# A two-layer diffusion backbone on 8 cores: loads in order of need, rope rows in several places, the second modulation amid the outputs, row squares on arrival, dependent units set further apart

## The chip, the cores and the metric

The kernel runs on the 8 cores of one Trainium2 chip, each with its own share of the data and no exchange between them. The metric is the device time of the slowest core, in microseconds (us). A core has five instruction streams: PE (TensorE; its weight loads are listed as PEld), DVE (VectorE), ACT (ScalarE), POOL (GpSimd) and SP (SyncE, which here only issues transfers). Each runs its own list in order, and they wait for each other on semaphores. POOL also issues transfers, above all those that turn float32 weights into bf16.

## The reference

Two layers over context tokens (16 sequences of 256) and over latent tokens (4 sequences of 2048), D = 1024. Each layer:

```
shift, scl, gate = split(silu(c) @ w_ada + b_ada)
xn   = rmsnorm(x, norm_g) * (1 + scl) + shift
q, k, v, z_a, h_c, b_c, c_c, z_c, u_p, z_p = split(xn @ w_in)     # 2816 columns
q, k = rmsnorm per head of 64, latent tokens also rotary (2-D); 8 query heads, 2 key heads
attn = softmax(q k^T / 8) v * silu(z_a)       # latent: own 2048 keys and 256 cached ones
conv = b_c * conv3(c_c * h_c) * silu(z_c)     # along the sequence
pool = (window means of u_p, widths 2 4 8 16, minus u_p) @ w_pool * silu(z_p)
x    = x + gate * (concat(attn, conv, pool) @ w_out)
```

After the second layer comes a last rmsnorm. The context keys and values of both layers are outputs too.

## The kernel before

A core holds one latent sequence of 2048 rows in SBUF as `xb`, of which it owns one half, and two context sequences. Work goes in groups of 512 rows. `P0` and `P1` are the context group in layers 0 and 1; `K0[i]` the four groups whose keys layer 0 makes, `S0[i]` the same four groups as queries, `K1[i]` and the two groups `S1[i]` of the own half in layer 1.

The order of work is written out by hand. `PROGRAM` is a list of pairs: an attention (or None) and a list of units. Every engine walks the same list and does its part of each unit. Beside a sample attention of 72 items (one item: two score matmuls, an exponential of 128x1024 on ACT, eight value matmuls) `spread` deals the units out over the items by the numbers in `COST`; a ("by", n) in the list says by which item the units ahead must be through. Units: Y scales rows by their root into `ybf`, N transposes and modulates them into `xn`, KV keys and values, Q and Z queries and gates of 128 rows, H the halo columns for convolution and pooling, f one of twelve feature blocks of 128 columns (u1, zp1, h0, ...), PO the small pooled matmul, O an output tile, MA half a piece of the modulation (1024x512 of `w_ada`), MT its transposition into columns, KC/QC the rotation of keys/queries, KT/QT their transposition, RL the load of the rope rows, RM their product with the gain, S the squares of a group's rows, XH the halo rows, AT the transposition of attended columns, W1 to W3 weight loads, CK the cached keys.

What matters for the order:

- SP's list starts with the modulation pieces of layer 0 (2 MB each, through eight buffers in `wo`, each half waiting for PE's use of the half before) and the four row groups of `xs` (2 MB each), alternating. W3 on POOL loads the other 10.5 MB of `w_in` (float32) and waits for a modulation piece.
- The rope rows of all groups share one tile `rp`; `rope_load` of a group waits until the last rotation of the group before is done.
- In an attention the PSUM banks for other work are two, taken in turn; a unit's first matmul waits until the bank's last reader is done. Outside an attention they are eight.
- POOL makes the root for each query's norm (`head_rstd`), one product of each rotation, and the pooling window of u1 (`window`). DVE makes the rest of the rotation and waits for POOL's product inside it.
- `late_stats` squares the rows of a layer-1 group when its Y unit comes, into `ybf`, so only when that tile is free.
- P0's residual rows `xr` lie in `R1`, the tile that `ybf` also lies in.

## Time and profile before

| | |
|---|---|
| time, median of 3 runs | 1300.56 us (1300.29 to 1305.06) |
| profiled execution: time, span of the slowest core | 1305.61 us, 1304.0 us |
| spans of the 8 cores | 1290.5 to 1304.0 us |
| mean granted clock of PE, slowest core | 0.872 of 2.4 GHz |
| exponentials of P0's attention start at | 210.5 us |
| of the four sample attentions of layer 0 | 287.0, 422.4, 550.8, 680.1 us |
| of P1's attention | 949.4 us |
| of the two sample attentions of layer 1 | 1051.8, 1182.5 us |

The trace is that of one execution on core 6, in microseconds from the first instruction. The busy time of an engine is the time in which it works, not waits; the chain of the page gives PE 47% of the span, DVE 15%, DMA 11%, ACT 10%. The granted clock is the share of PE's full clock; PE runs at one of two levels, 1.2 or 2.4 GHz, and a stretch's number is the mean over it.

### The profile page before, as it was taken

The numbers are of one execution on the slowest core, as the hardware profiler recorded it, in microseconds if no ns is written. First come the engines' busy times: TensorE is split into PE (matmuls) and PEld (weight loads), VectorE is DVE, ScalarE is ACT, GpSimd is POOL, SyncE is SP. The second block draws the span as 40 slices with busy tenths as digits, with TensorE's granted clock in tenths as the row PEclk, the third lists the DMA queues.
The fourth block names the chain that finished last, engine by engine and source line by source line (L and its number), as shares of the span: only waits on it lengthen the run. The fifth ranks groups of instructions, "written<-read, shape, count | busy, mean of one in ns | idle before, by whom it ended". The sixth has DMA issues, their size and how long they took to land.

```text
span 1304.0 us, 20960 instructions; the slowest of 8 cores (1290.5 to 1304.0 us)
## 1 busy us (share of the span) xinstructions
PE 978.6 (75%) x7996; PEld 494.8 (38%) x7996; DVE 527.9 (40%) x955; ACT 635.0 (49%) x800; POOL 353.1 (27%) x405
## 2 busy tenths in 40 slices
PE   3564786787898978897889684758845798789775
PEld 0143433334444444444444133543432344344432
DVE  0053674562453335424532011453754743543303
ACT  1144323125675667666766134770241166567881
POOL 1124331433240224032403001234404433312204
PEclk8777898888898889988999876788977898899997
DMA  9994108313000000000004992203100002000101
GB/s 253 297 235 79 33 1 119 28 33 121 2 9 1 1 2 9 1 2 2 13 10 102 213 222 25 82 25 59 39 2 9 9 1 82 2 1 4 63 1 65
DMA packets 41059, 73.49 MB, mean 56 GB/s; under 512 B 8896, under 2 KB 17344, under 8 KB 40960
## 3 DMA queue, kind: packets, MB, share of 16 engines
q1 hardware_dynamic: 27360, 52.07, 13.5%
q0 software_dynamic: 13600, 20.09, 10.4%
q8 instruction: 64, 1.05, 0.3%
q14 instruction: 35, 0.29, 0.1%
HBM read 78.85 MB, written 9.45 MB: 68 GB/s over the span
## 4 chain that ended last, share of the span: by engine, by line
PE 47%; DVE 15%; DMA 11%; ACT 10%; issue 8%; POOL 5%; SPq 1%; DVEq 1%; POOLq 0%; ACTq 0%
PE pp L562 10%; PE pp L599 9%; PE pp L665 7%; PE pp L692 6%; ACT pt L891 6%; PE pp L514 5%; DMA R<-w_ada 4%; DMA wo<-w_ada 4%; PE pp L448 2%; DMA rp<-rows 2%; DVE R L943 2%; POOL rs L1336 2%; PE pp L491 2%; PE pp L535 1%; DVE R L1144 1%
## 5 line engine op out<-in xcount | busy, mean ns | idle before, releaser
L891 ACT ACTIVATE pt<-pp 128x1024 bf16<-128x1024 f32 x448 | 451.9, 1024 | 285.3 <-PE pp L665 249.9
L562 PE MATMUL pp<-xn,wi 128*128 128x512 bf16 x768 | 203.9, 402 | 10.0 <-DVE R L1098 3.6
L692 PEld LDWEIGHTS pp<-V,pt 128*128 128x128 bf16 x2368 | 116.5, 102 | 88.1 <-issue 23.0
L692 PE MATMUL pp<-V,pt 128*128 128x65 bf16 x2368 | 128.7, 200 | 10.8 <-ACT pt L891 6.9
L1412 POOL TENSOR_TENSOR xb<-R,xb 128x512 f32<-128x512 f32 x56 | 70.9, 1267 | 185.5 <-DVE R L1165 185.5
L665 PE MATMUL pp<-qg,KT 64*128 64x512 bf16 x576 | 118.0, 408 | 0.3 <-DVE R L1124 0.2
L562 PEld LDWEIGHTS pp<-xn,wi 128*128 128x128 bf16 x768 | 68.2, 102 | 106.6 <-issue 37.5
L1165 DVE TENSOR_TENSOR R<-pp,gbc 128x512 f32<-128x512 f32 x64 | 44.0, 691 | 131.3 <-PE pp L599 129.8
L514 PE MATMUL pp<-wi,xn 128*128 128x512 bf16 x256 | 83.6, 464 | 13.8 <-DVE qg L1063 13.8
L599 PE MATMUL pp<-wo,mix 128*128 128x512 bf16 x256 | 76.1, 405 | 9.9 <-DVE mix L1156 9.9
L468 PE MATMUL pp<-identb,R 128*128 128x128 bf16 x480 | 45.1, 255 | 49.3 <-DVE R L943 40.0
L1329 POOL TENSOR_SCALAR ss<-ss 128x8 f32<-128x8 f32 x42 | 13.4, 319 | 243.3 <-DVE ss L983 243.1
L692 PE MATMUL pp<-xb,pt 128*128 128x65 bf16 x1152 | 61.9, 198 | 18.9 <-ACT pt L891 14.3
L599 PE MATMUL pp<-wo,mixf 128*128 128x512 bf16 x256 | 75.5, 397 | 0.0
L1405 POOL TENSOR_TENSOR mixf<-R 128x512 bf16<-128x512 f32 (+1 forms) x16 | 18.5, 1154 | 209.2 <-DVE R L1128 209.2
L692 PEld LDWEIGHTS pp<-xb,pt 128*128 128x128 bf16 x1152 | 52.4, 100 | 57.6 <-ACT pt L891 36.7
L1336 POOL TENSOR_TENSOR rs<-ss,half 128x8 f32<-128x8 f32 x42 | 71.9, 1712 | 8.7 <-POOL ss L1329 8.4
L535 PE MATMUL pp<-wi,xn 128*128 128x512 bf16 x256 | 67.1, 391 | 6.8 <-DVE R L1020 6.8
L491 PE MATMUL pp<-wi,xn 128*128 128x256 bf16 x320 | 52.0, 328 | 22.6 <-ACT xn L770 12.9
L448 PE MATMUL pp<-wo,scs 128*32 128x512 f32 x96 | 39.6, 793 | 38.9 <-DMA wo<-w_ada 28.0
L770 ACT ACTIVATE xn<-pp,mdc,gsc_s 128x512 bf16<-128x512 bf16 x60 | 43.0, 777 | 48.2 <-PE pp L468 47.8
L921 DVE COPY R<-pp 128x512 f32<-128x512 f32 x12 | 8.3, 692 | 128.6 <-PE pp L448 128.6
(157 smaller groups left out, 1277.7 us busy)
## 6 DMA issues: line engine op xcount, KB each, us to landing
wo<-w_ada SPq DMA_DIRECT2D x48, 256.0 KB, 10.6
xb<-xs SPq DMA_DIRECT2D x4, 2048.0 KB, 18.2
wi<-w_in POOLq DMA_DIRECT2D x2, 3072.0 KB, 58.0
qg<-w_ada SPq DMA_DIRECT2D x24, 256.0 KB, 7.1
R<-w_ada SPq DMA_DIRECT2D x24, 256.0 KB, 8.6
wi<-w_in POOLq DMA_DIRECT2D x4, 1024.0 KB, 27.1
ys<-xb SPq DMA_DIRECT2D x8, 512.0 KB, 2.6
rp<-rows POOLq DMA_DIRECT2D x14, 256.0 KB, 3.3
```

Source lines behind the costliest of these rows:

```text
L448: mm = first(e.matmul(banks[b][32 * g:32 * g + 32, :], lhsT=scs32[:, k, :], rhs=wpiece(l, k), start=(kk == 0), stop=(kk == 1), skip_group_ ...
L468: tr = first(e.transpose(bankb[b][:, kk * 512 + i * 128:kk * 512 + (i + 1) * 128], ybf[:, i, (2 * kp + kk) * 128:(2 * kp + kk + 1) * 128], ...
L491: mm = first(e.matmul(banks[b][:, ti * 256:(ti + 1) * 256], lhsT=xn[:, k, i * 128:(i + 1) * 128], rhs=wi[:, k, KO:KO + 256], start=(k == 0 ...
L514: mm = first(e.matmul(banks[b], lhsT=xn[:, k, i * 128:(i + 1) * 128], rhs=wi[:, k, QO:QO + 512], start=(k == 0), stop=(k == 7)))
L535: mm = first(e.matmul(banks[b], lhsT=xn[:, k, i * 128:(i + 1) * 128], rhs=wi[:, k, ZAO:ZAO + 512], start=(k == 0), stop=(k == 7)))
L562: mm = first(e.matmul(banks[b], lhsT=wi[:, k, FEATS[name]:FEATS[name] + 128], rhs=xn[:, k, :], start=(k == 0), stop=(k == 7)))
L599: mm = first(e.matmul(banks[b], lhsT=(mix[:, k, :] if k < 4 else feats(t, k - 4))[:, i * 128:(i + 1) * 128], rhs=wo[:, k, nn * 512:(nn + 1 ...
L665: mm = e.matmul(banks[st + ab], lhsT=KT[64 * ab:64 * ab + 64, kt * 128:(kt + 1) * 128], rhs=q[64 * ab:64 * ab + 64, j, :], start=True, sto ...
L692: mm = e.matmul(banks[4 + ab][:, 66 * i:66 * i + 65], lhsT=pt[:, idx % NPT, ab * 512 + i * 128:ab * 512 + (i + 1) * 128], rhs=V[:, vt, ab, ...
L891: e.activation(out=pt[:, idx % NPT, :], in_=pp[:, st * 512:(st + 2) * 512], func=AF.Exp, scale=0.125)._wait_ge(*at("st", a, idx)).then_inc ...
L1336: e.tensor_tensor(out=rs[:, s, :], in0=ss[:, s, :], in1=half[:], op=ALU.pow).then_inc(*up("pool_rs", *key))
L1412: e.tensor_tensor(out=x, in0=R3[:, m % 2, :], in1=x, op=ALU.add)._wait_ge(*at("dve_om", t, i, nn)).then_inc(*up("pool_acc", t, i, nn))
```

## The change

- **Loads.** SP issues pieces 0 and 1, row group 0, pieces 2 and 3, then row groups 1 to 3. W3 stands ahead of the second S and waits for piece 3's first half. Piece 4 waits for the gate weights.
- **Rope rows** lie in halves of `mixf` (`rope(t)`), two groups' at the start, the others loaded one or more groups ahead; `rope_free` and `rope_read` hold the waits. `rp` is gone.
- **Modulation of layer 1** runs through `R2` instead of `R3`, so it can stand between output units: two pieces amid them, the rest behind. Layer 0's pieces 4 and 5 move behind P0's attention.
- **Squares** of K1[1], K1[2], P1 and K1[3] are taken by S units ahead of their Y.
- **Order of units** (`proj_units`): first query and gate before the halo; rotations and transpositions later; both convolution halves ahead of the pooled matmul. Part of the next group's units goes into P0's and P1's attention. `keys_values_whole` (KX) makes a group's keys outside an attention as one unit over k, starting with the first pair of `xn`.
- P0's residual rows move to `qg[:, 0]`.

```diff
-COST = {"MA": 4, "MT": 3, ...
+COST = {"MA": 5, "MT": 5, ...
-def next_rope(t):
-def key_end(t):
-def key_phase(groups, behind, early=()):
+def key_phase(groups, behind, early=(), whole=False):
-        u += [("Y", after), ("KV", t, 0), ("KV", t, 1)] + (key_end(groups[i - 1]) if i else [])
+        u += [("Y", after)] + ([("KX", t)] if whole else []) + [("KV", t, 0), ("KV", t, 1)] + ([("KT", groups[i - 1])] if i else [])
         u += [("S", x) for x in early[i:i + 1]] + norm_units(after)[1:] + [("RM", t), ("KC", t)]
+        u += [("RL", x) for x in list(groups)[i + 1:i + 2] if i]
 def proj_units(t, keys=()):
-    u = [("XH", t), ("H", t)] if s else []
-    u += [("Q", t, 0)] + list(keys) + [("Q", t, 1)] + ([("RM", t)] if s else []) + [("QC", t, 0), ("Z", t, 0), ("QC", t, 1), ("Z", t, 1)]
-    u += [("QT", t, 0), ("Q", t, 2), ("Z", t, 2), ("QT", t, 1), ("Q", t, 3), ("QC", t, 2), ("Z", t, 3), ("QC", t, 3)]
-    u += (next_rope(t) if s else []) + [("f", t, "u1"), ("QT", t, 2), ("f", t, "zp1"), ("QT", t, 3)]
-    u += [("f", t, x) for x in ("u0", "zp0", "h0", "c0")] + [("PO", t, 1)]
-    u += [("f", t, x) for x in ("zc0", "b0")] + [("PO", t, 0)] + [("f", t, x) for x in ("h1", "c1", "zc1", "b1")]
+    u = [("XH", t)] if s else []
+    u += [("Q", t, 0), ("Z", t, 0)] + ([("H", t), ("RM", t)] if s else []) + [("Q", t, 1)] + list(keys)
+    u += [("QC", t, 0), ("Z", t, 1), ("Z", t, 2), ("QC", t, 1), ("QT", t, 0), ("Q", t, 2), ("Z", t, 3), ("QT", t, 1), ("Q", t, 3)]
+    u += [("QC", t, 2), ("f", t, "u1"), ("QC", t, 3), ("f", t, "zp1"), ("QT", t, 2)]
+    u += [("f", t, "u0"), ("QT", t, 3)] + [("f", t, x) for x in ("zp0", "h0", "c0", "h1", "c1")] + [("PO", t, 1)]
+    u += [("f", t, x) for x in ("zc0", "b0")] + [("PO", t, 0)] + [("f", t, x) for x in ("zc1", "b1")]
+def mixed_units(out, mod):
+    return out[0:2] + mod[0:2] + out[2:5] + mod[2:5] + out[5:8]
 PROGRAM = [
...
-    (P0, norm_units(S0[0])),
-    (None, [("AT", P0, 3)] + proj_units(S0[0])),
+    (P0, norm_units(S0[0]) + proj_units(S0[0])[0:4]),
+    (None, mod_units(0, (4, 5)) + [("AT", P0, 3)] + proj_units(S0[0])[4:]),
...
-    (S0[3], [("W1",), ("AT", S0[2], 3)] + out_units(S0[2]) + [("by", 20)] + mod_units(1, range(6)) + [("W3", 1), ("by", 44)]
-     + norm_units(K1[0]) + [("CK", 1)] + key_phase(K1[0:3], P1) + key_end(K1[2])),
+    (S0[3], [("W1",), ("AT", S0[2], 3)] + mixed_units(out_units(S0[2]), mod_units(1, range(6))) + [("RL", K1[0]), ("RL", K1[1]), ("by", 20)]
+     + mod_units(1, range(6))[5:] + [("W3", 1), ("by", 42)]
+     + norm_units(K1[0]) + [("S", K1[1]), ("CK", 1)] + key_phase(K1[0:3], P1, (K1[2], P1))),
...
-    (P1, norm_units(K1[3])),
+    (P1, norm_units(K1[3]) + [("KV", K1[3], 0), ("KV", K1[3], 1)]),
...
-        rp = T("rp", [128, 4, 128], F32)
-        xr = R1[:].bitcast(F32).rearrange("p (i c) -> p i c", i=2)
+        xr = qg[:, 0].rearrange("p a b -> p (a b)").bitcast(F32).rearrange("p (i c) -> p i c", i=2)
+        strips = [R3, R2[:, 0:2048].bitcast(F32).rearrange("p (s c) -> p s c", s=2)]
...
+            def keys_values_whole(t):
+                b = [take((t, "kv", i2), ("dve_kb", t, i2)) for i2 in range(2)]
+                for k in range(8):
+                    if k % 2 == 0:
+                        e.wait_ge(*at("dve_xn" if k // 2 % 2 else "act_xn", t, k // 2))
+                    for i in range(4):
+                        mm = first(e.matmul(banks[b[i // 2]][:, (i % 2) * 256:(i % 2 + 1) * 256], lhsT=xn[:, k, i * 128:(i + 1) * 128],
...
                     window(e, t, 1, "pool_w", ("act_u", t, 1), (ub1, wc1, wd1), nseg, L)
+                    wait(("pool_w", t, 5))
...
-                        wait(("pe_ma", 0, 2, 1))
+                        wait(("pe_ma", 0, 3, 0))
```

The first place is SP's queue at the start of the program: cst_s the constants, wo the buffers of the modulation pieces (eight transfers a piece), xb the row groups. Before:

```order
L1541 DMA cst_s<-cst 128x64
L1536 DMA wo<-w_ada 128x512 x8
L1503 DMA xb<-xs 128x4x1024
L1544 DMA bcol_s<-bcol 128x48
L1536 DMA wo<-w_ada 128x512 x8
L1503 DMA xb<-xs 128x4x1024
L1536 DMA wo<-w_ada 128x512 x8
L1503 DMA xb<-xs 128x4x1024
L1536 DMA wo<-w_ada 128x512 x8
L1503 DMA xb<-xs 128x4x1024
L1503 DMA qg<-xp 128x4x1024
```

And in the changed kernel:

```order
L1588 DMA cst_s<-cst 128x64
L1583 DMA wo<-w_ada 128x512 x16
L1550 DMA xb<-xs 128x4x1024
L1592 DMA bcol_s<-bcol 128x48
L1583 DMA wo<-w_ada 128x512 x16
L1550 DMA xb<-xs 128x4x1024 x3
L1550 DMA qg<-xp 128x4x1024
```

One row group instead of three now stands ahead of the fourth piece, and three groups stand behind it.

The second place is POOL in the projection of S0[1], beside the attention of S0[0]: the products of the rotations write R from R and rp (or mixf), L1329 and L1336 (L1378 and L1385) are the roots, L1278 to L1305 (L1327 to L1354) the pooling window of u1. Before:

```order
L1356 TENSOR_TENSOR rp<-rp,gtab_s 128x512
L1375 TENSOR_TENSOR R<-R,rp 128x512 x2
L1329 TENSOR_SCALAR ss<-ss 128x8
L1336 TENSOR_TENSOR rs<-ss,half 128x8
L1329 TENSOR_SCALAR ss<-ss 128x8
L1336 TENSOR_TENSOR rs<-ss,half 128x8
L1375 TENSOR_TENSOR R<-R,rp 128x512 x2
L1350 DMA rp<-rows 128x4x128
L1278 TENSOR_SCALAR R<-uph,cst_s 128x8
L1279 TENSOR_SCALAR R<-uph,cst_s 128x8
L1286 TENSOR_TENSOR R<-R 128x527
```

And now:

```order
L1385 TENSOR_TENSOR rs<-ss,half 128x8
L1420 TENSOR_TENSOR R<-R,mixf 128x512
L1327 TENSOR_SCALAR R<-uph,cst_s 128x8
L1328 TENSOR_SCALAR R<-uph,cst_s 128x8
L1335 TENSOR_TENSOR R<-R 128x527
L1338 TENSOR_TENSOR R<-R 128x525
L1342 TENSOR_TENSOR R<-R 128x521
L1344 TENSOR_TENSOR R<-R 64x513
L1354 TENSOR_TENSOR R<-R,ptab_s 64x8 x4
L1420 TENSOR_TENSOR R<-R,mixf 128x512
L1451 TENSOR_TENSOR mixf<-R 128x512 x2
```

The product for query 3 stood ahead of the window together with that of query 2, and now stands behind it.

The third place is PE amid the output units of the attention of S0[3]: wo with mix or mixf is an output tile, scs a modulation half piece, V with pt and KT the attention's own. Before, the last output matmuls and the first modulation:

```order
L599 MATMUL pp<-wo,mixf 128x512 x2
L692 MATMUL pp<-V,pt 128x65 x8
L665 MATMUL pp<-qg,KT 128x512 x2
L448 MATMUL pp<-qg,scs 32x512 x4
L692 MATMUL pp<-V,pt 128x65 x8
L665 MATMUL pp<-qg,KT 128x512 x2
L586 MATMUL pp<-identb,att 128x128 x4
L448 MATMUL pp<-R,scs 32x512 x4
```

And now, after the second of the eight output units:

```order
L638 MATMUL pp<-wo,mixf 128x512 x2
L469 MATMUL pp<-qg,scs 32x512 x4
L733 MATMUL pp<-V,pt 128x65 x8
L706 MATMUL pp<-qg,KT 128x512 x2
L469 MATMUL pp<-R,scs 32x512 x4
L733 MATMUL pp<-V,pt 128x65 x8
L706 MATMUL pp<-qg,KT 128x512 x2
L638 MATMUL pp<-wo,mix 128x512 x2
```

The first modulation piece now stands ahead of six of the output units.

## Rows read from the trace of the kernel before

**Rows 1.** The page: the span, and each engine's busy time, share and instructions.

```profile
span 1304.0 us, 20960 instructions; the slowest of 8 cores (1290.5 to 1304.0 us)
...
PE 978.6 (75%) x7996; PEld 494.8 (38%) x7996; DVE 527.9 (40%) x955; ACT 635.0 (49%) x800; POOL 353.1 (27%) x405
```

**Rows 2.** Stretches: length, PE, PEld, DVE, ACT, POOL busy, clock, DMA share, GB/s.

```profile
69.80:146.10 76.30, 40.10 (x339) 33.24 (x340) 40.82 (x80) 34.38 (x67) 28.22 (x36) 0.75 0.59 121
...
422.40:550.80 128.40, 109.66 (x1060) 56.77 (x1058) 54.06 (x98) 83.84 (x93) 33.55 (x37) 0.93 0.01 3
...
680.10:871.00 190.90, 139.08 (x1161) 69.58 (x1158) 47.78 (x93) 103.50 (x135) 35.84 (x42) 0.85 0.52 114
```

**Rows 3.** Time order, 0 to 70 us, SP, POOL, PE: start, length, instruction, wait.

```profile
45.87 4.72 SPq L1536 DMA_DIRECT2D wo<-w_ada  x8
...
48.42 2.74 POOL L1422 DMA_DIRECT2D wi<-w_in  x3 [1.79 <-PE pp L448]
...
66.31 1.02 PE L448 MATMUL pp<-wo,scs 128*32 128x512 f32 x2 [0.72 <-DMA wo<-w_ada]
```

**Rows 4.** DMA issues of 20 to 60 us: count, KB each, us to landing.

```profile
wi<-w_in POOLq DMA_DIRECT2D x1, 3072.0 KB, 61.4
```

**Rows 5.** Time order, layer 0's keys, 99 to 152 us, POOL, DVE, PE.

```profile
99.90 0.86 POOL L1350 DMA_DIRECT2D rp<-rows  x1
...
114.84 1.26 POOL L1356 TENSOR_TENSOR rp<-rp,gtab_s 128x512 f32<-128x512 f32 x1 [11.12 <-DMA rp<-rows]
...
129.40 1.86 DVE L1012 TENSOR_TENSOR R<-R,rp 128x128 bf16<-128x128 bf16 x4 [2.81 <-POOL rp L1356]
...
151.69 0.38 PE L503 MATMUL pp<-identb,R 128*128 128x128 bf16 x4 [2.49 <-DVE R L1003]
```

**Rows 6.** Time order, PE with the wait ahead of it, and one of DVE.

```profile
244.03 0.53 PE L526 MATMUL pp<-identb,R 128*128 128x128 bf16 x4 [5.16 <-DVE R L1042]
...
323.99 1.87 PE L468 MATMUL pp<-identb,R 128*128 128x128 bf16 x16 [8.32 <-DVE R L943]
...
907.33 0.59 PE L503 MATMUL pp<-identb,R 128*128 128x128 bf16 x4 [4.90 <-DVE R L1003]
...
938.06 0.38 PE L572 MATMUL pp<-R,pwb 128*128 128x512 bf16 x1 [1.87 <-DVE R L1144]
...
957.61 2.74 DVE L943 TENSOR_SCALAR R<-xb,rstd 128x1024 bf16<-128x1024 f32 x4 [7.80 <-POOL rstd L1316]
...
960.50 0.58 PE L468 MATMUL pp<-identb,R 128*128 128x128 bf16 x4 [10.81 <-DVE R L943]
...
990.47 1.43 PE L547 MATMUL pp<-xh,wi 128*128 128x16 bf16 x48 [8.09 <-POOL xh L1391]
...
1007.29 0.59 PE L526 MATMUL pp<-identb,R 128*128 128x128 bf16 x4 [6.62 <-DVE R L1042]
```

**Rows 7.** Time order, the projection inside the second sample attention, PE and POOL.

```profile
478.73 0.40 PE L526 MATMUL pp<-identb,R 128*128 128x128 bf16 x4 [2.65 <-DVE qg L1063]
482.35 1.03 PE L514 MATMUL pp<-wi,xn 128*128 128x512 bf16 x2 [3.23 <-DVE qg L1063]
...
507.37 0.32 POOL L1278 TENSOR_SCALAR R<-uph,cst_s 128x8 bf16<-128x8 f32 x1
...
512.84 0.77 POOL L1305 TENSOR_TENSOR R<-R,ptab_s 64x8 bf16<-64x8 bf16 x4
```

**Rows 8.** Two lines of POOL, all of the span: count, ns min/median/max, starts.

```profile
L1286 POOL TENSOR_TENSOR R<-R x8: 1062/1063/1491, 170.3 to 1138.2; 128x527 bf16<-128x527 bf16 x6, 128x542 bf16<-128x542 bf16 x2
...
L1375 POOL TENSOR_TENSOR R<-R,rp x24: 1151/1223/1352, 241.9 to 1135.7; 128x512 bf16<-128x512 bf16 x24
```

**Rows 9.** Time order, the fourth sample attention, POOL and PE.

```profile
711.98 2.67 POOL L1422 DMA_DIRECT2D wi<-w_in  x3
...
788.01 1.05 PE L458 MATMUL pp<-cst_s,R 128*128 128x2 f32 x8
...
875.44 0.58 PE L503 MATMUL pp<-identb,R 128*128 128x128 bf16 x4 [5.79 <-DVE R L1015]
```

More of the change, by code:

```diff
@@ L609, in unit @@
                     yield from normed(u[1], u[2])
-                elif kind == "KV":
+                elif kind == "KX":
+                    yield from keys_values_whole(u[1])
+                elif kind == "KV" and u[1] not in WHOLE:
                     yield from keys_values(u[1], u[2])
```

140 lines of the change are left out of this document (85 added, 55 removed).

## The prediction

> **What bounds the kernel now.** I read the page first. On the slowest core the tensor engine (PE) is busy 978.6 of 1304.0 us and no other engine passes 635 [rows 1]: the kernel is set by PE's work and by the gaps between pieces of it, and a change of order can only win gaps, or the half clock that follows them. The table by stage shows where the gaps are [rows 2]. The key phase of layer 0 (69.8 to 146.1) has PE busy 40.1 of 76.3 us at a granted clock of 0.75. An ordinary stage of attention with a projection beside it (422.4 to 550.8) has 109.7 of 128.4 at 0.93, so some 19 us idle. The attention that carries layer 1's modulation and keys has 139.1 of 190.9. Then I read, stage by stage, PE's instructions in order of time with the wait ahead of each, and followed the longest back through VectorE (DVE), ScalarE (ACT), GpSimd (POOL) and the queues of SyncE (SP).
>
> **The loads at the start.** Before, the fourth modulation piece is issued at 45.9 us, behind three row groups of 2 MB each on the same queue, and PE ends with it at about 67 [rows 3]. Now two of those groups stand behind it, so the modulation should end near 47. That alone is not a gain: the first keys then wait for the second row group, since ACT squares that group ahead of the first group's evacuations, and the later groups share the DMA engines with the projection weights. What sets the end of this phase is elsewhere. POOL issues the three weight blocks from 48.4 to 51.2, and the largest lands 61.4 us after its issue, near 111.7 [rows 3, 4]. The rope rows of the second group are issued at 99.9, and POOL starts on them at 114.8 after a wait of 11.1 [rows 5]. Now the first two groups' rows come at the start, but the third group's are issued about 90 (my estimate: two groups of keys take 30 us, as from 69.8 to 99.9, and start at about 60, once the second row group is there and squared). If they land just behind the large block, some 2 us earlier than before through the earlier issue, they are there at 112; the table is scaled at 113.3 and DVE rotates the third group's keys at 113.4 instead of 129.4 [rows 5]: **-16**. From there to the first query of P0 the chain is as before (129.4 to 146.1), less the 2.5 us for which PE waits ahead of the transposed keys of P0, which now stand two units later: **-3** with it. By contention alone, 15 us from issue to landing as the row of 99.9 shows, the rows would land at 105 and the gain would be 23; I take the block's end, because the row also has the table landing only 3 us after the block. The Trainium skill (DMA: Bandwidth & Descriptors, "Queues, rings and completion order") says that each DMA engine consumes the descriptors of one ring in order; by that rule the table cannot pass the block, and the sum would have 16 and not 23. Bounds: -5 (the weights' issue slips to 60) to -26.
>
> **P0, its attention, the first sample projection.** The pooled matmul moves behind h1 and c1, which takes away a wait such as the 1.87 of P1 [rows 6]: **-2**. The last two modulation pieces, with a wait for the second of them, move behind P0's attention and cost the same there, so nothing. Two query and gate units and the halo move into that attention, and the first transposed query comes with its chain done: its 5.16 us go [rows 6], and a little of the attention's own idle time: **-6** (-12 to +3). If the cover fails, the attention, 8 items long, simply grows by the 5 us of matmuls put into it.
>
> **First sample attention.** PE waits 8.32 us for the normalized rows, because their tile held P0's residual rows until their store had landed [rows 6]. Those rows now lie elsewhere. DVE's four scalings, 2.7 us as in DVE's row of [rows 6], stay: **-5**.
>
> **Projections inside an attention (four).** Removed: the 2.65 and 3.23 us at the first transposed query [rows 7]; the rope table's scaling is now ahead of the second query's root, and the rotation is followed by two gates, not preceded by them. With the smaller waits I count 8.5; the other half of the stage's 19 idle us hangs on the attention itself. Added: the rotation of query 3 on POOL stands behind the whole pooling window of u1, which ran from 507.4 to 513.6, 6.2 us [rows 7]. DVE waits for it inside that rotation, and queued behind it is the gate of zp1, which frees one of the only two PSUM banks; u0 waits for that bank. From the end of u1: window 6.2, product 1.2 [rows 8], sum, gate and handovers 2 to 3, some 10 us, against 3.5 of matmuls and attention: 6.5. With 1.5 at h0 and c1, whose banks now wait for later DVE work, 8 are added: **-2** over four stages (bounds -24 and +20: no such wait, or 5 us more at each). Outside attention there are eight banks, but the last transposed query waits for the same product, about 6 us, against waits of 3 and 4 removed: **+1** for both. The window's first sum took 1062 ns in most cases and 1491 at most [rows 8]; with all four sums at the long value a window would be 1.6 us longer, which lies inside the bound. The Trainium skill (GPSIMD Engine Reference, "Specifications") says that GpSimd's SBUF interfaces are shared with VectorE and contend with its instructions of two SBUF inputs; now two such products of DVE stand beside the window, so by that rule six windows would cost up to 10 us more.
>
> **Layer 1's modulation.** Before, POOL issues three weight blocks at 712.0, just as the first piece is used and the second asked for, and PE is done at 789 [rows 9]: 77 us, in which five pieces load beside the weights or after them. Now two pieces load and run among the eight output units, before POOL reaches the weights. That lengthens the first 20 items by some 8 us of PE work and waiting, to about 720, and the third piece is there when they end. The three pieces left then load beside the weights. The weights take some 58 us, as before (61.4 for the same block at the start [rows 4]), so I have the modulation end at 778: **-11**. The output units are 64 of the 90 units of cost before item 20, so their attention items hide their DVE and POOL steps as before. The keys' squares come a step earlier (**-2**), and the transposed keys of the third group no longer hold PE for 5.79 us at the end [rows 9]: **-5**.
>
> **Layer 1's P1 and what follows.** Transposed keys of P1: 4.90, pooled matmul 1.87 [rows 6]: **-7**. P1's attention stands 10.81 us for squares, root and scaling of the last group; DVE is idle 7.80 of them for the root before its 2.74 of scaling. Squares and root are now done before, and only P1's last features can still hold the tile: -6. The keys' matmuls of that group go into the attention (-2). The halo's 8.09 and the first transposed query's 6.62 are covered by the units now ahead of them (-14) [rows 6]: **-22** together.
>
> **The sum.** 16 + 3 + 2 + 6 + 5 + 2 - 1 + 11 + 2 + 5 + 7 + 22 = 80. The profiled execution took 1305.6; it becomes 1225.6. The median of the three runs lies 5.0 lower, 1300.6: I predict **1221**.
>
> **The rivals.** *The loads give nothing*: the second row group comes so late that every key step shifts, and the rotation of the third group's keys starts at 129 again. For it: the same bytes have to come in, whatever their order. Against: the second group's table alone held DVE and PE from 100 to 115. 1221 + 16 = 1237. *The window's wait is double what I count* (12 us per projection instead of 6.5): for it, two banks and an in-order DVE; against, no row shows this order. 1221 + 6 x 5.5 = 1254. *More gain*: the rope rows pass the block (7 more); the clock of the key phase rises from 0.75 to the 0.90 of other stages, which makes 33 of PE's 40 us [rows 2] (7 more); and layer 1's last pieces finish before its weights do (10 more): 1197. *The change does not do what it says in layer 1*: pieces 3 to 6 wait as long as six did, 1221 + 11 = 1232. *Slower than before*: the wait for POOL's window at u0 and at the last transposed query costs so much that it eats all else; it decides from 80 / 6 = 13 us above my 6.5, 20 us in each of the six sample projections. That would need window, product, sum and gate to take 24 us where the rows give 10, as if the window could start only after the next unit's. 1308 or more.
>
> **Chances.** Forecast as it stands (1209 to 1233) 0.43; loads give nothing 0.13; modulation gains nothing 0.07; window doubled 0.15; more gain 0.17; slower 0.03; no change within 0.5%, by several of these, 0.02. Half a percent, 6.5 us, is about what a measurement of this kernel can tell from none. The range goes from 1192 (the case of 1197, a little further) to 1260 (the doubled window with part of the loads' loss). Faster 0.95, same 0.02, slower 0.03.
>
> **What the new profile would show.** Modulation done by 50 us and P0's first query near 128, with POOL waiting on a rope load until about 112. In every sample projection no wait at the first transposed query, and one of about 6 us at u0 with DVE's gate of zp1 as its releaser. Layer 1's modulation done about 100 us after that attention's start, before 109. No wait of 8 us at the first transposes of the second sample group or at the last halo, and P1's attention with some 5 us instead of 10.8. I am wrong if the key phase still ends after 140, or if the sample stages (128 us) grow.

## The result, and the profile after

| | before | after |
|---|---|---|
| median of four runs, us | 1301.7 (1300.3 to 1305.1) | 1277.5 (1267.1 to 1286.5) |
| ratio, 95% interval | | 0.975 (0.970 to 0.980) |
| profiled run / its span, slowest core | 1305.6 / 1304.0 | 1267.1 / 1265.5 |

The change made the kernel faster by 2.5%. Some of the after runs fell into the chip's disturbed state, which the median contains and the ratio leaves out. The forecast was 1221, with a range from 1192 to 1260: in the profiled executions 80 us were to go and 38.5 went. The page, as in [rows 1]:

```profile
span 1265.5 us, 20895 instructions; the slowest of 8 cores (1258.3 to 1265.5 us)
...
PE 940.8 (74%) x7891; PEld 491.9 (39%) x7996; DVE 519.0 (41%) x955; ACT 637.2 (50%) x800; POOL 354.5 (28%) x405
```

PE's share is where it was (105 matmul rows are missing on this core). As medians of the eight cores the span fell by 36 us: 18 are idle time of PE (326.9 to 309.0), and its busy time fell by 19 (969.8 to 950.9), mostly because 184 us of it were at the lower clock level for 216. The forecast had taken 80 us away. To find those that stayed I cut both spans at the first exp of each attention, which no edit moves out of its place (core 6 before, core 4 after; forecast is the sum of its terms in that stretch):

| stretch | before | after | forecast | measured |
|---|---|---|---|---|
| start, P0, first sample projection | 287.0 | 271.0 | -26.5 | -16.0 |
| S0[0]'s attention | 135.4 | 130.1 | -5.5 | -5.3 |
| S0[1], S0[2], S1[0] | 388.5 | 393.1 | -1.5 | +4.6 |
| S0[3]'s attention, its outputs, P1's projection | 269.3 | 264.3 | -25 | -5.0 |
| P1's attention, K1[3], S1[0]'s projection | 102.4 | 85.5 | -21.5 | -16.9 |
| S1[1] and the end | 121.5 | 121.5 | 0 | 0 |

Only S0[0]'s attention and the last stage came as forecast. First the stretches that answer to [rows 2]: the key phase of layer 0 (from the end of the modulation at 53 to P0's first query), S0[1]'s stage, and S0[3]'s attention. The columns are those of [rows 2].

```profile
53.00:136.10 83.10, 41.79 (x343) 34.84 (x344) 41.42 (x83) 38.17 (x76) 29.31 (x38) 0.69 0.83 186
401.10:532.30 131.20, 105.89 (x1042) 56.08 (x1058) 51.98 (x98) 84.09 (x94) 34.38 (x37) 0.93 0.01 3
662.50:857.40 194.90, 138.39 (x1163) 71.42 (x1166) 47.92 (x93) 105.05 (x135) 37.92 (x45) 0.82 0.49 114
```

The modulation ends 16 us earlier (53.4 for 69.2), the first query only 10 (136.1 for 146.1), so the key phase grew from 76.3 to 83.1 us. S0[3]'s attention up to the mark of [rows 2] (871.0, now 857.4) was to lose 13 us and took 4 more. The 5 us for the third group's transposed keys lie behind that mark, at 875.44. Next the key phase of layer 0 in order of time, POOL and PE, which answers to [rows 5]:

```profile
95.28 0.87 POOL L1396 DMA_DIRECT2D mixf<-rows  x1
...
120.86 1.26 POOL L1401 TENSOR_TENSOR mixf<-mixf,gtab_s 128x512 f32<-128x512 f32 x1 [15.82 <-DMA mixf<-rows]
```
```profile
124.76 0.59 PE L542 MATMUL pp<-identb,R 128*128 128x128 bf16 x4 [17.70 <-DVE R L1062]
```

The third group's rope rows are issued at 95.3 and are there at 120.9; PE waits 17.7 us for them. The projection inside S0[0]'s attention in order of time, POOL, DVE and PE:

```profile
356.87 0.78 POOL L1354 TENSOR_TENSOR R<-R,ptab_s 64x8 bf16<-64x8 bf16 x4
357.97 1.16 POOL L1420 TENSOR_TENSOR R<-R,mixf 128x512 bf16<-128x512 bf16 x1 [0.33 <-POOL R L1354]
359.16 0.43 DVE L1089 TENSOR_TENSOR R<-R 128x512 bf16<-128x512 bf16 x1 [5.69 <-POOL R L1420]
359.51 0.68 DVE L1147 SCALAR_TENSOR_TENSOR R<-R,pp 128x512 bf16<-128x512 bf16 x1
...
360.64 1.49 PE L601 MATMUL pp<-xn,wi 128*128 128x512 bf16 x3 [8.46 <-DVE R L1147]
```

This is the chain that the forecast described: window (its last row, L1354), query 3's product, DVE's sum, the gate of zp1 (L1147), and u0. The wait is 8.5 us and stands in each of the four projections inside an attention. Last, the table of PE's waits from S0[3]'s attention to the end of P1's projection, largest first (line and what was waited for, us in total, times, longest):

```profile
PE pp L489 <- ACT xn L815: 11.2, 3, 5.3
PE pp L489 <- DVE R L990: 9.9, 1, 9.9
PE pp L469 <- DMA R<-w_ada: 9.7, 9, 2.6
PE pp L469 <- DMA qg<-w_ada: 8.8, 6, 2.8
PE pp L733 <- DVE R L1284: 5.0, 2, 4.6
PE pp L625 <- DVE att L1288: 4.3, 1, 4.3
PE pp L617 <- DMA xb<-ck: 3.8, 1, 3.8
```

Before, the same list for this stretch was led by the same pieces, and its largest entry behind ACT's evacuations was 1.7:

```profile
PE pp L448 <- DMA qg<-w_ada: 10.4, 8, 3.1
PE pp L468 <- DVE R L943: 9.9, 1, 9.9
PE pp L448 <- DMA R<-w_ada: 8.1, 7, 2.7
PE pp L578 <- DMA xb<-ck: 7.0, 1, 7.0
PE pp L503 <- DVE R L1015: 5.8, 1, 5.8
```

So the modulation still waits 18.5 us for its pieces, as it did, and 11.2 us stand behind ACT where there were 1.7: transposes of normalized rows (L489) wait for ACT's evacuations (L815).

### The profile page after: what moved, and what is told of

Read it like the earlier page. It is cut to its first block, busy times and chain, and to the rows that moved or that the text cites. A ratio compares the mean times of both kernels' runs of the same rounds, so it can differ in the third digit from the quotient of the medians.

```text
span 1265.5 us, 20895 instructions; the slowest of 8 cores (1258.3 to 1265.5 us)
## 1 busy us (share of the span) xinstructions
PE 940.8 (74%) x7891; PEld 491.9 (39%) x7996; DVE 519.0 (41%) x955; ACT 637.2 (50%) x800; POOL 354.5 (28%) x405
## 4 chain that ended last, share of the span: by engine, by line
PE 49%; DVE 12%; DMA 11%; ACT 10%; issue 10%; POOL 7%; DVEq 1%; SPq 0%; POOLq 0%; ACTq 0%
PE pp L638 9%; PE pp L601 8%; PE pp L706 8%; PE pp L733 7%; ACT pt L936 6%; DMA R<-w_ada 4%; PE pp L553 4%; PE pp L574 3%; PE pp L469 3%; DMA mixf<-rows 2%; DMA wo<-w_ada 2%; PE pp L489 2%; DVE R L990 2%; PE pp L530 2%; POOL R L1420 1%
## 5 line engine op out<-in xcount | busy, mean ns | idle before, releaser
L601 PE MATMUL pp<-xn,wi 128*128 128x512 bf16 x732 | 195.9, 400 | 49.8 <-DVE R L1147 33.8
L601 PEld LDWEIGHTS pp<-xn,wi 128*128 128x128 bf16 x768 | 67.5, 101 | 140.8 <-issue 35.0
L489 PE MATMUL pp<-identb,R 128*128 128x128 bf16 x480 | 48.1, 273 | 47.7 <-DVE R L990 33.6
L1451 POOL TENSOR_TENSOR mixf<-R 128x512 bf16<-128x512 f32 (+1 forms) x16 | 18.5, 1155 | 226.9 <-DVE R L1177 215.0
L638 PE MATMUL pp<-wo,mix 128*128 128x512 bf16 x235 | 70.3, 400 | 13.9 <-DVE mix L1205 11.7
L553 PE MATMUL pp<-wi,xn 128*128 128x512 bf16 x234 | 66.7, 404 | 13.2 <-DVE xn L1005 8.0
L1378 POOL TENSOR_SCALAR ss<-ss 128x8 f32<-128x8 f32 x42 | 13.5, 320 | 223.1 <-DVE ss L1030 222.9
L1385 POOL TENSOR_TENSOR rs<-ss,half 128x8 f32<-128x8 f32 x42 | 72.4, 1723 | 8.7 <-POOL ss L1378 8.4
L638 PE MATMUL pp<-wo,mixf 128*128 128x512 bf16 x243 | 71.2, 394 | 2.1 <-issue 2.1
L574 PE MATMUL pp<-wi,xn 128*128 128x512 bf16 x243 | 66.4, 400 | 3.8 <-DVE R L1067 2.1
L489 PEld LDWEIGHTS pp<-identb,R 128*128 128x128 bf16 x480 | 39.7, 124 | 57.4 <-issue 40.7
L706 PE MATMUL pp<-qg,xb 64*128 64x512 bf16 x288 | 58.7, 405 | 0.8 <-DVE R L1177 0.7
L815 ACT ACTIVATE xn<-pp,mdc,gsc_s 128x512 bf16<-128x512 bf16 x60 | 42.9, 777 | 26.4 <-PE pp L489 26.1
L469 PE MATMUL pp<-wo,scs 128*32 128x512 f32 x96 | 35.5, 759 | 26.5 <-DMA wo<-w_ada 15.5
```

What stands on the lines that cost most here:

```text
L469: mm = first(e.matmul(banks[b][32 * g:32 * g + 32, :], lhsT=scs32[:, k, :], rhs=wpiece(l, k), start=(kk == 0), stop=(kk == 1), skip_group_ ...
L489: tr = first(e.transpose(bankb[b][:, kk * 512 + i * 128:kk * 512 + (i + 1) * 128], ybf[:, i, (2 * kp + kk) * 128:(2 * kp + kk + 1) * 128], ...
L553: mm = first(e.matmul(banks[b], lhsT=xn[:, k, i * 128:(i + 1) * 128], rhs=wi[:, k, QO:QO + 512], start=(k == 0), stop=(k == 7)))
L574: mm = first(e.matmul(banks[b], lhsT=xn[:, k, i * 128:(i + 1) * 128], rhs=wi[:, k, ZAO:ZAO + 512], start=(k == 0), stop=(k == 7)))
L601: mm = first(e.matmul(banks[b], lhsT=wi[:, k, FEATS[name]:FEATS[name] + 128], rhs=xn[:, k, :], start=(k == 0), stop=(k == 7)))
L638: mm = first(e.matmul(banks[b], lhsT=(mix[:, k, :] if k < 4 else feats(t, k - 4))[:, i * 128:(i + 1) * 128], rhs=wo[:, k, nn * 512:(nn + 1 ...
```

## The experiments

All compare with the kernel before in the same job. As the edits touch one or two stretches each, the verdicts rest mainly on the stretches, given as the median of the eight cores; the changed kernel's, from its second profile, are 179.7 us to P0's first exp, 93.2 to S0[0]'s, 131.1, 130.2, 130.6 for the sample stages, 264.4 from S0[3]'s to P1's (eight cores 260.1 to 266.8), 85.4, 131.7, 119.1.

### The changed kernel again

> The changed kernel once more, as the yardstick of this group on one chip. Both theories: ratio to the kernel before 0.97 to 0.98, stages as in its first profile (start to the end of P0's projection 177 us, S0[3]'s attention 195 us, the stretch from P1's attention to S1[0]'s 85 us).

1278.7 us median, ratio 0.976 (0.968 to 0.985). The yardstick holds; in the stretches above, two runs of it differ by up to 3 us in those that load weights and by 0.8 elsewhere. So an effect in S0[3]'s stretch is known to some 3 us (its median is 264.4 here, 261.3 in the first profile).

### Query piece 3 ahead of the window

```
-    u += [("QC", t, 2), ("f", t, "u1"), ("QC", t, 3), ("f", t, "zp1"), ("QT", t, 2)]
+    u += [("QC", t, 2), ("QC", t, 3), ("f", t, "u1"), ("f", t, "zp1"), ("QT", t, 2)]
```

> Edit: query piece 3's unit (QC, 3) stands ahead of the feature u1, so POOL computes its row factor and rotation product before the 7 us window; nothing else differs from the changed kernel. Theory A (the 8.45 us wait of TensorE at u0 in each projection within an attention is DVE's rotation of query piece 3, held by POOL's product that stands behind the window): the wait at u0 falls below 1 us in S0[1], S0[2], S0[3] and S1[1], each of these attentions gets 6 to 8.5 us shorter, and with the projections outside attentions the sum is 25 to 38 us. Rival B (DVE's own queue or the banks hold u0, POOL's product is only the last to arrive): the wait stays above 5 us behind another releaser and the sum is under 8 us. Rival C (the window is pushed back by the 3 to 4 us of query 3's work on POOL, and the pooled matmul or the first feature product then waits): half of the gain comes back as a wait at the pooled matmul, sum 10 to 20 us.

Ratio 0.952 (0.947 to 0.957), 1247.9 us. The stretches with a sample projection become 87.8, 126.0, 124.4, 124.0 and 126.9, and P1's, which has one behind its attention, 80.9: 5.4, 5.1, 5.8, 6.6, 4.8 and 4.5 less, 32 in all (the last stage, without a projection, is 1.5 longer). Theory A, with two corrections: the attentions get 5 to 7 us shorter, mostly less than its 6 to 8.5, and u0's wait does not vanish. The waits at L601 behind DVE's gate, four of them, over the whole span in the changed kernel and in this one:

```profile
PE pp L601 <- DVE R L1147: 33.8, 4, 8.5
```
```profile
PE pp L601 <- DVE R L1147: 10.6, 4, 2.9
```

The sample stages are now 4 to 5 us below the kernel before (124 for 128 to 129): the units that were set apart do bring something, and one place in the order had given it all back. It is about half of the 8.5 us that the forecast counted as removed; 2.7 us of the rest are the wait left at u0.

### Rope rows of the third and fourth group at the start

```
-par, h = (1, K0.index(t) % 2) if t in K0 else ...
+par, h = (int(t in K0[:2]), K0.index(t) % 2) if t in K0 else ...
...
             rope_load(K0[1])
             gains_in(0)
+            rope_load(K0[2])
+            rope_load(K0[3])
```

(the halves' semaphores and the waits that free them follow)

> Edit: the rope rows of the third and fourth key group get halves of the other parity of the feature buffer, and are loaded at the start, ahead of the weight block; nothing else differs. Theory A (the key phase is held by those rows, which stand behind the 3 MB block in POOL's ring): POOL's 15.8 us wait for them and TensorE's 17.7 us wait before the third group's transposed keys go, P0's first query product starts at 120 to 125 us instead of 136, and the whole is 11 to 16 us shorter. Rival B (the key phase is held next by the Q and Z blocks or by row groups of x, which land within a few us of the rope rows): first query product at 131 us or later, sum 0 to 5 us. Rival C (0.5 MB more at the start pushes the first modulation pieces back): the modulation ends 2 to 3 us later than 53 us, and the gain is smaller by as much.

Ratio 0.967 (0.962 to 0.971). The first stretch is 165.2 us, 14.5 less (12.4 less than in the first profile). POOL scales the third group's rows without a wait for a load, and PE's wait there is 2.0 us:

```profile
109.98 1.26 POOL L1399 TENSOR_TENSOR mixf<-mixf,gtab_s 128x512 f32<-128x512 f32 x1
```
```profile
113.88 0.38 PE L540 MATMUL pp<-identb,R 128*128 128x128 bf16 x4 [2.00 <-DVE R L1060]
```

(the first is the third group's scaling). P0's first query comes at 123.9 us for 138.1, as theory A has it. Rival C's delay is there too, but small: the modulation ends at 57.8 us for 55.6.

### The order of the first loads alone, in the kernel before

```
-wait(("pe_ma", 0, 2, 1))
+wait(("pe_ma", 0, 3, 0))
...
 pieces_in(0, 0)
+pieces_in(0, 1)
 group_in(0)
...
-pieces_in(0, 1)
+pieces_in(0, 2)
+pieces_in(0, 3)
 group_in(1)
...
+wait(("d_wiZ", 0))
 pieces_in(0, 4)
```

> Edit: the kernel before, with the order of the first loads alone changed as in the changed kernel: modulation pieces ahead of the row groups, the weight block issued half a modulation product later, pieces 4 and 5 after the Z block. Rope rows keep their single buffer. Theory A (pieces first give the modulation's 16 us, and the key phase follows it): the first exp of P0's attention comes 10 to 16 us earlier than the 208 to 210 us of before, and the whole is shorter by as much. Rival B (the key phase waits for rope rows behind the weight block, which does not land earlier, whenever the modulation ends): the modulation ends at about 53 us but the first exp comes 0 to 5 us earlier only. Rival C (the pieces 4 and 5, moved behind the Z block, are late for the modulation's end, which in this order stands ahead of P0's attention): a wait of 5 us or more there.

Ratio 1.004 (1.002 to 1.006), and the first exp 5.7 us later than before (214.8 for 209.1). The modulation ended at 54 (median of the eight cores), 15 us earlier, and POOL shows what took that back (core 4):

```profile
64.84 2.91 POOL L1422 DMA_DIRECT2D wi<-w_in  x3
...
91.08 0.86 POOL L1350 DMA_DIRECT2D rp<-rows  x1
...
121.19 1.26 POOL L1356 TENSOR_TENSOR rp<-rp,gtab_s 128x512 f32<-128x512 f32 x1 [26.42 <-DMA rp<-rows]
```

The weights went out at 64.8, not 48.4. Their unit stands behind the statistics of the second row group, as in the kernel before, and ACT can start on those rows only at 59, not 41; the second group's rope rows wait behind the weights until 121. Rival B with an addition. So the load order is worth nothing by itself. That it pays in the changed kernel because the weight unit and the first rope rows were moved with it is my reading; no run has those two edits alone.

Three kernels also show how the time of the 3 MB block depends on what loads beside it. From its issue to its landing, what SP's queue (q1) moved beside it (packets, MB, share of 16 engines), in this run, in the kernel before and in the changed one:

```profile
q1 hardware_dynamic: 1968, 5.04, 33.8%
```
```profile
q1 hardware_dynamic: 3357, 8.22, 43.2%
```
```profile
q1 hardware_dynamic: 3243, 10.02, 48.1%
```

The block took 50.6, 61.4 and 66.3 us: in these three, the more bytes load beside it, the longer it takes. In the changed kernel 1.8 MB more load beside it than before, since two more row groups stand behind the fourth piece.

### Layer 1's weight blocks behind the modulation

```
 if u[1] == 0:
     wait(("pe_ma", 0, 3, 0))
+else:
+    wait(("pe_ma", 1, 5, 0))
```

> Edit: the Q, Z and F blocks of layer 1's input weight (5.2 MB on POOL's ring) wait until the first half of the last modulation product is done, so they no longer share the DMA engines with the modulation's pieces; nothing else differs. Theory A (the modulation amid the outputs gained nothing because its pieces 2 to 5 share the engines with this load: DMA 1.0 busy from 712 to 762 us, TensorE waiting 18.5 us in all for pieces): these waits fall to under 7 us, the modulation ends 8 to 14 us earlier, S0[3]'s attention is 8 to 14 us shorter, and the whole too. Rival B (each piece waits for its half buffer to be read, so the round of issue, landing and read sets the pace whatever else loads): the waits stay at 13 us or more, sum under 4 us. Rival C (the weights then land after P1's projection asks for them): the modulation is faster, but a new wait of 5 us or more stands at P1's first queries or features.

Ratio 0.985 (0.982 to 0.987), slower than the changed kernel: the stretch is 272.8 us. Half of theory A is right, since the waits for pieces fell from 19.2 to 3.6 us (core 0), and then came this:

```profile
737.26 2.65 POOL L1468 DMA_DIRECT2D wi<-w_in  x3 [24.29 <-PE pp L469]
756.85 0.79 POOL L1480 DMA_DIRECT2D xb<-ck  x1 [3.53 <-DVE R L990]
```
```profile
814.75 0.26 PE L617 MATMUL pp<-identb,xb 128*128 128x128 bf16 x1 [53.26 <-DMA xb<-ck]
```

64 KB of cached keys, issued 20 us behind the blocks on POOL's queue, were used 58 us after their issue; they landed at 814.6, 3 us after the largest block (811.5). None of the three theories had named it. In the changed kernel the blocks go out 75 us ahead of the keys and have landed (at 767.6 on core 0) before the keys are issued (784.1), so the 3.8 to 7.7 us that PE waits for them there are not a wait behind the blocks.

### Cached keys first, then the blocks

```
-     + mod_units(1, range(6))[5:] + [("W3", 1), ("by", 42)]
-     + norm_units(K1[0]) + [("S", K1[1]), ("CK", 1)] + ...
+     + mod_units(1, range(6))[5:] + [("by", 42)]
+     + norm_units(K1[0]) + [("S", K1[1]), ("CK", 1), ("W3", 1)] + ...
```

> Edit: layer 1's Q, Z and F blocks are issued after the load of layer 1's cached keys (one unit later in the table), which itself comes after the modulation; nothing else differs from the changed kernel. In the run with the late blocks the waits for modulation pieces fell from 19.2 to 3.6 us, but TensorE then stood 53 us for the 64 KB of cached keys, behind the 5.2 MB in POOL's ring (7.7 us in the changed kernel). Theory A (two effects of one block: it shares the engines with the pieces, and the ring holds the cached keys behind it): both waits go, together under 6 us instead of 27, and the stretch from S0[3]'s attention to the end of P1's projection (261 to 267 us) is 14 to 22 us shorter. Rival B (the key phase is held by ACT and DVE anyway and the time comes back there): stretch shorter by 8 us or less. Rival C (the blocks now land too late for P1's projection): a new wait of 5 us or more at its first queries, stretch shorter by 10 us or less.

Ratio 0.952 (0.947 to 0.957), 1244.2 us: the stretch is 231.5 (225.9 to 240.5), 33 us less (30 against the first profile), more than theory A gave. Little of it can come from the ring: PE's wait for the cached keys is 2.9 us for 7.7 on core 0, 2.7 for 4.9 as the median of the eight cores. Ahead of the first transposes of layer 1's keys, this kernel and the changed one, both core 0:

```profile
754.22 1.44 PE L489 MATMUL pp<-identb,R 128*128 128x128 bf16 x12 [10.17 <-DVE R L990]
```
```profile
783.68 1.44 PE L489 MATMUL pp<-identb,R 128*128 128x128 bf16 x12 [10.17 <-DVE R L990]
```

Counted from the first exp of that attention (664.4 and 665.1) that is 89.8 and 118.6 us, so 29 of the 33 us are gone in the modulation's part. The listed waits for pieces (5.5 us for 19.2) explain only half of them. The pieces' transfers of 256 KB land much faster, shown for the changed kernel from 711 to 772 us and for this one from 710 to 752 (count, KB each, us from issue to landing):

```profile
R<-w_ada SPq DMA_DIRECT2D x9, 256.0 KB, 15.1
qg<-w_ada SPq DMA_DIRECT2D x8, 256.0 KB, 12.4
```
```profile
R<-w_ada SPq DMA_DIRECT2D x10, 256.0 KB, 5.5
qg<-w_ada SPq DMA_DIRECT2D x8, 256.0 KB, 4.3
```

The stretch from the weight blocks' old place to the end of the modulation, the changed kernel and this one, with the columns of [rows 2]:

```profile
711.10:772.00 60.90, 41.94 (x245) 13.64 (x244) 4.84 (x12) 16.27 (x17) 0.58 (x1) 0.86 0.93 192
```
```profile
710.40:752.00 41.60, 30.73 (x279) 14.18 (x278) 5.84 (x16) 23.57 (x28) 1.27 (x2) 0.94 0.57 164
```

The second stretch has more PE instructions in less busy time, at a higher clock and with the DMA engines half free. Over the eight cores (medians) the part from the attention's first exp to the end of the modulation takes 74.1 us for 104.9, with the same PE instructions. PE's idle time in it falls by 15 us. Its busy time falls by 16 (86.0 to 69.8): 9 of them are the clock (3.0 us of busy time at the lower level for 21.4), and the other 7 are waiting inside rows that are drawn as busy.

### The squares amid the modulation

```
-...[5:] + [("W3", 1), ("by", 42)]
+...[5:8] + [("S", K1[0])] + ...[8:11] + [("S", K1[1])] + ...[11:14] + [("S", K1[2])] + ...[14:] + [("W3", 1), ("by", 42)]
```

(and the squares' unused output goes to the buffer R3, free there)

> Edit: the row squares of layer 1's first three key groups are computed by ACT while the modulation runs (output to the free strip buffer), not amid the key phase; nothing else differs. Theory A (a burst of four squares, 5.0 us, stands in ACT's order ahead of the evictions and exps that TensorE needs: its waits of 5.3, 5.2 and 4.9 us in the key phase, and part of the 10.2 us ahead of the first transposes): the stretch from S0[3]'s attention to the end of P1's projection is 9 to 18 us shorter, and at least two of the three waits of about 5 us are gone. Rival B (ACT has slack there, TensorE's waits at the transposes come from the length of the norm chain on DVE): the waits stay, sum under 3 us. Rival C (the squares now hold the exps in the modulation stretch, and the time moves there): that part gets 5 us or more longer.

Ratio 0.988 (0.984 to 0.991), the stretch 274.3 us: inconclusive for the squares, because POOL worked off their statistics ahead of the weight unit, the blocks went out late, and PE waited 65 us for the cached keys (slowest core), as in the run with the late blocks. The waits behind ACT did fall from 11.1 to 6.4. So I repeated it with the cached keys first:

> Edit: the kernel with the cached keys ahead of the weight blocks (stretch from S0[3]'s attention to the end of P1's projection 226 to 240 us, median of the eight cores 232), and besides it the squares of layer 1's first three key groups in the modulation stretch. In the earlier trial of these squares POOL, which works off the statistics in order, issued the weights only behind the modulation, and the cached keys came 65 us late; here that cannot happen. Theory A (bursts of squares, 5 us each, held evictions that TensorE needs: waits of 11.2 us behind ACT and 9.9 to 14 us behind the normed rows): the stretch gets 7 to 14 us shorter again. Rival B (they only move the waits to other releasers): within 3 us. Rival C (in the modulation stretch the squares hold the exps): that part 4 us longer, the sum 0 to 5.

Ratio 0.948 (0.945 to 0.952), the stretch 223.4 for 231.5: **-8**, the sum that theory A gave. Rival C's cost is there too: the part up to the modulation's end is 6.7 us longer (80.8 for 74.1), and the key phase behind it gives back 14.7. Two waits fall: those behind ACT to 6.4 from 11.2, and those for DVE's normalized rows, which were in the kernel before as well (9.9), to 5.5 from 10.2 (core 0). So the 8 us are not the price of the squares that the change had moved; they include those of K1[0], which it had left where they were. Of the waits behind ACT this one is left:

```profile
806.51 0.61 PE L490 MATMUL pp<-identb,R 128*128 128x128 bf16 x4 [5.22 <-ACT xn L819]
```

It stands behind P1's squares, the one burst that I could not move, since P1's rows arrive late (their load is issued at 759.6 us).

### The modulation not mixed with the outputs

```
-mixed_units(out_units(S0[2]), mod_units(1, range(6))) + ... + mod_units(1, range(6))[5:] + [("W3", 1), ("by", 42)]
+out_units(S0[2]) + ... + mod_units(1, range(6)) + [("W3", 1), ("by", 44)]
```

> Edit: one part undone: layer 1's modulation stands after the output products again, with the costs and the mark at item 44 of the kernel before; nothing else differs from the changed kernel. The forecast gave this part 11 us. Theory A (pieces and weight block together fill the DMA engines from item 20 on, so the mixing only changes which of them waits): the stretch from S0[3]'s attention to the end of P1's projection changes by less than 4 us either way. Rival B (the mixing does give its 11 us, and another part of the change takes them back in the key phase): the stretch is 8 to 14 us longer than with the mixing.

Ratio 0.976 (0.972 to 0.980), the stretch 266.3 for 264.4 (261.3 in the first profile): 2 to 5 us, which theory A fits better than rival B. The whole kernel is as fast as with the mixing (0.976). And with the cached keys ahead of the blocks:

> Edit: the kernel with the cached keys ahead of the weight blocks, and layer 1's modulation not mixed with the outputs (costs and mark of the kernel before). Theory A (mixing was worth nothing in the changed kernel only because the weight block shared the engines with the pieces; without the block the pieces need some 10 us each, and six behind item 20 take 60 us where four take 40): the stretch, 232 us with the mixing, is 6 to 14 us longer. Rival B (a piece's round is short enough to hide behind the items of this stretch either way, so that the mixing is worth nothing): within 3 us.

Ratio 0.952 (0.948 to 0.955), as with the mixing (0.952). The stretch is 234.9 for 231.5, 3.4 us where three decide: closer to rival B, so theory A's reason for the small effect is out. The mixing does bring the modulation's end forward, by 8 us in both surroundings (112.8 to 104.9 us after the attention's first exp, and 82.5 to 74.1), but 42 of the attention's 72 items are done by then instead of 44, and the two others still have to follow (an item that runs alone takes 1.5 us from one exp to the next). The forecast gave it 11 us; it is worth 2 to 5 in this stretch in either surroundings, and 1 us or nothing in the sum of the stretches.

### P0's attention without the sample's first units

```
-    (P0, norm_units(S0[0]) + proj_units(S0[0])[0:4]),
+    (P0, norm_units(S0[0])),
```

> Edit: one part undone: the first four units of S0[0]'s projection stand behind P0's attention again instead of within it; the rest is the changed kernel. The forecast gave P0's attention and this projection 6 us; the stretch from the first exp of P0's attention to the first of S0[0]'s took 91 to 95 us in the changed kernel (92 to 94 before, with the modulation's end in another place). Theory A (the units fill idle slots of P0's attention, and what they gain is lost to the waits of 5.0 and 5.6 us at its ends): without them the stretch is 3 to 6 us longer. Rival B (P0's attention has no idle slots worth filling, since its eight items are bound by TensorE): within 1.5 us. Rival C (the units delay the first transposes): the stretch gets shorter without them.

Ratio 0.974 (0.970 to 0.977); the stretch is 91.6 us for 93.2, and everything else as in the changed kernel. Between rivals B and C: filling this attention brings nothing.

### Together

> Edits together: query piece 3 ahead of u1, rope rows of the third and fourth key group loaded at the start, cached keys ahead of layer 1's Q, Z and F blocks, three groups of squares in the modulation stretch, and five empty attention items between the rows of K1[0] and its transposes (covers the 10 us wait for DVE's normed rows). If all effects add: 31 (query piece) + 12 (rope) + 18 (blocks) + 12 (squares) + 5 (empty items) = 78 us off the changed kernel's 1265 us of span, 1190 us. Rival (they share time: the key phase is held by ACT's and DVE's work per item): 1205 to 1215 us.

**1188.8 us, ratio 0.910 (0.907 to 0.914)**: it beats both kernels. The span of the slowest core is 1185.9. In the medians of the stretches it is 89 us below the changed kernel, and the four effects measured one by one (32, 14.5, 33 and 8) come to 88: they add, and the rival is out. What the empty items give was not measured alone:

```profile
span 1185.9 us, 20903 instructions; the slowest of 8 cores (1172.6 to 1185.9 us)
...
PE 924.4 (78%) x7891; PEld 485.9 (41%) x7996; DVE 523.4 (44%) x955; ACT 637.9 (54%) x800; POOL 355.9 (30%) x405
```

## Why the prediction was wrong

The direction held, and of the steps some held and some did not; the size was half of what was forecast. By its own steps:

- **Loads and rope rows** (16 + 3). The steps came in the order drawn: modulation done at 53 for the 47 to 50 forecast, rope rows issued at 95 for 90, and landing behind the block. The block was mis-sized: the forecast took its 61.4 us over, although row groups had moved beside it; with 10.0 MB there for 8.2 it took 66.3 and landed at 117.1 for 111.7. The rows landed 3.6 us behind it (2.7 before) and not with it, so POOL started on them at 120.9 instead of 112. First query at 136.1 for 128: the terms of 19 were 10. The rule cited there from the Trainium skill (DMA: Bandwidth & Descriptors, "Queues, rings and completion order"), that one ring is consumed in order, agrees with the runs that bear on it: rope rows behind the block in the changed kernel (15.8 us of POOL's wait) and in the kernel with the load order alone (26.4), and 64 KB of cached keys behind the late block (53 us). In all of them the small load landed about 3 us behind the block. The rival of rows that pass the block is out.
- **P0's attention and the first sample projection** (6, and 2 for the pooled matmul). From P0's first query on, this stretch lost 6.0 us, near the forecast's 7.5, but by luck. P0's attention and the sample projection, with the two modulation pieces that moved, take 93.9 us for 92.9 where 6 were to go: that step failed, and in its place is nothing. The fill can be taken out and the stretch is no longer. The last transposed query of the projection waits 5.6 us behind POOL's window (3.2 before), and the first transposes 5.0 (2.0 before); both took what the 5.16 at the first transposed query (now 3.45) gave. P0's own projection gave 7.0 instead (41.0 for 48.0): 3 of waits, and 4 because PE ran it at a granted clock of 1.00 for 0.90.
- **S0[0]'s attention** (5): measured 5.3 for 5.5 with its projection's part, in part by luck. The wait for the rows fell by 4.1 (8.3 to 4.2), and the projection in it has the same 8.5 us at u0 as the stages that grew; PE's clock of 0.95 for 0.90 made up for it.
- **Projections within an attention** (2 over four, 1 outside). The mechanism was described link by link and is what the trace shows. Its size was short: 8.5 us at u0 for 6.5. So three stages grew 4.6 together instead of shrinking 1.5 (S0[1]'s is 131.2 for 128.5), one of the two signs by which the forecast said that it would be wrong. With query 3 ahead of the window, these stages fall 4 to 5 us below before. The window with its two small rows took 7.05 us (350.60 to 357.65) for 6.2 in [rows 7], +0.8 each, or 5 for six where the forecast allowed up to 10 for it. In the direction this agrees with the rule of the Trainium skill (GPSIMD Engine Reference, "Specifications") on interfaces shared with VectorE: a sum and a product of DVE, each of two inputs, stood beside the two rows that doubled (at 350.65 and 350.99).
- **Layer 1's modulation** (11). The step that failed most. The forecast said that the three pieces left after item 20 load beside the weights in the weights' time, that the modulation ends at 778, 98 us after its attention's start, and that all of this comes off the whole. It ended 107 us after the start for 109 (medians of the eight cores 104.9 for 110.4). In its place: blocks and pieces share the engines from 708 on (DMA share 0.94 from 709 to 769, 199 GB/s), each 256 KB of a piece takes 12 to 15 us where it takes 4 to 6 with the blocks out of the way, and PE waits for pieces as before (18.5 us for 18.5). Taking the blocks out of the way brings 33. The mixing alone brings the modulation's end forward by 8 us, but 2 to 5 of them arrive at the end of the stretch.
- **Early squares** (2). The sign was wrong. Each burst of four squares holds ACT 5.0 us, and the evacuations behind it are what PE's transposes wait for: 11.2 us for 1.7. From the modulation's end to the mark the stretch grew from 82.0 to 88.4. What the moved squares cost by themselves was not measured: with those of K1[0] moved too, the stretch gives 8.
- **Third group's transposed keys and P1's projection** (5 and 7). The waits named are gone (5.79, 1.87, and 4.90 to 2.07). Behind the mark of S0[3]'s attention, where all three stood, the stretch is 69.4 us for 78.4: 9 of the 12. PE's wait for the attended columns grew by 2 (4.27 for 2.19).
- **P1's attention, halo, first transposed query** (22, with 0.5 for the last query): 16.9. The halo's 8.09 is gone and the 10.81 is 4.4, as forecast, but the 6.62 at the transposed queries did not go. Three of them wait 3.1, 3.2 and 5.0 us for products on POOL, 11.3 for 9.8 before.

Of the 41.5 us missing, the modulation's and squares' stretch holds 20 (17 of it up to the mark), the first one 10.5 (9 of it the loads and rope rows), the projections' order 6 and P1's 4.6. I had given the cases for these (modulation gains nothing, loads give less, window costs more) separate chances and priced each alone, where it stays inside the range; together they lie outside it.

What stays open: why no more than 2 to 5 of the mixing's 8 us arrive (two attention items explain 3), what the moved squares cost alone, and what the load order, the weight unit's place and the first rope rows give each.

## What to carry to other kernels

A transfer costs twice, by the engines that it shares and by what stands behind it in its queue: list for each large load both what runs beside it and what is issued after it, and put small loads with a near reader first. A load's time from an old trace holds only with the same bytes beside it. When dependent units are set further apart, look at what they now stand behind on the slowest helper engine: here one 7 us window between two short products was paid wherever the consumer had only two buffers. Before moving a step earlier, look at what stands behind it in the queue that it enters: squares held nearly nothing before and 11 us of evacuations after. And when work is spread over a fixed number of items, an earlier end of one part is no gain by itself: count the items that are then still to come.

## What the runs showed of the hardware that was not expected

- A 64 KB load stood 58 us from issue to landing behind 5.2 MB on one queue whose blocks were issued 20 us ahead of it, and landed 3 us after the largest of them.
- Two queues slow each other: transfers of 256 KB on SP's queue took 12 to 15 us beside 5.2 MB on POOL's, 4 to 6 without; and a 3 MB block on POOL's took 50.6, 61.4 and 66.3 us with 5.0, 8.2 and 10.0 MB on SP's.
- Waits listed for a transfer understate it where matmuls trickle in: 19.2 us of listed waits fell to 5.5, and the stretch lost 29. PE's busy time for the same instructions fell with it, 86.0 to 69.8 us, and only 9 of these 16 are the clock.
- Small POOL rows doubled beside DVE operations of two inputs: 0.57 and 0.69 us in all six windows, for 0.32 and 0.30 in the kernel before where DVE did nothing beside them.
